# A three-section block kernel: carried states in matmuls of their own, a residual added on TensorE, and reordered work around two normalisations

## The edit

In the SSD stage the states of a pair of heads are multiplied by C in three matmuls of their own (128 x 128, both heads at once) in work bank 2. VectorE multiplies the decay in as it takes the result out; the product of decay and C, and the carried part of the pair's accumulation, are gone. The pair's decay is kept for one head on each half of the partitions. The second pair's carried matmuls stand after strip k = 4, and the next decays are fetched once the eviction is done.

At the start of the gated network three strips run abreast, the fourth is broken up around the two matmul steps of the norm, and three strips get their low part from VectorE. At the end TensorE adds h and the scaled result for five of eight tiles, by two matmuls with the identity, ScalarE copies the sum out, and each tile is stored by itself. In the last head of the recurrence some sums, subtractions and the sigmoid gates of the output change their place.

```diff
 SPREAD_FIRST = [(g, k) for g in range(1, GROUPS) for k in (2, 5) if (g, k) not in ((5, 5), (6, 2))]
-LOCAL = [AT["xo"] + n for n in range(4, 8)]
+LOCAL = [AT["xo"] + n for n in range(4, 8)] + [AT["gu0"] + n for n in range(4, 7)]
+BY_PE = 5
 SUBBED = sorted(DIRECT + LOCAL)
...
-            def strip_pair(j, X, xn):
-
-                for n in (j, j + 1):
+            def strips_abreast(j, count, X, xn):
+
+                for n in range(j, j + count):
                     low_ready(n)
                     pe.wait_ge(bank_free[n % 4], n // 4)
                 for k in range(KT):
                     pe.wait_ge(x_ready, xn[k] + 1)
-                    for s in (j % 4, (j + 1) % 4):
+                    for s in [n % 4 for n in range(j, j + count)]:
                         hi, lo = wh[s][:, k * P:(k + 1) * P], wl[s][:, k * P:(k + 1) * P]
                         mm(bank[s][:, :], hi, tile(X[0], k), start=(k == 0), stop=False)
                         mm(bank[s][:, :], hi, tile(X[1], k), start=False, stop=False)
...
-            def norm_cols(k, done=None, total=None):
+            def norm_cols(k, done=None, total=None, between=None):
...
                 parts = [(total or ssum)] + ([] if done is None else [sq[:, 1, :]])
                 for n, part in enumerate(parts):
                     if n:
+                        if between:
+                            between()
...
             norm_spread(NORM["final"], 1)
             norm_cols(NORM["pre"], total=fsum)
-            strip_pair(AT["dt"], XA, tiles_from("pre"))
...
                     last.then_inc(wk_done[q], 1)
 
+            def pair_carried(g, q):
+
+                w = work_bank(("yc", g, q), 2)
+                pe.wait_ge(sem("g_st"), 2 * g + q + 1)
+                for c in range(1, TT):
+                    last = mm(w[:, c * P:(c + 1) * P], Ss[:, c - 1, :], xfs[g % 2][3][:, c * P:(c + 1) * P],
+                              start=True, stop=True)
+                last.then_inc(wk_done[2], 1)
+
             def pair_out(g, q):
 
                 w = work_bank(("y", g, q), q)
-                pe.wait_ge(sem("g_st"), 2 * g + q + 1)
                 pe.wait_ge(sem("g_cp"), 2 * g + q + 1)
                 for c in range(TT):
                     for hh in range(2):
                         last = mm(w[hh * 64:(hh + 1) * 64, c * P:(c + 1) * P],
                                   xdt[:, c, q * P + hh * 64:q * P + (hh + 1) * 64],
-                                  Mm[:, hh, c * P:(c + 1) * P], start=True, stop=(c == 0))
-                    for hh in range(2 if c else 0):
-                        last = mm(w[hh * 64:(hh + 1) * 64, c * P:(c + 1) * P],
-                                  Ss[:, c - 1, hh * 64:(hh + 1) * 64],
-                                  Ab[:, hh, c * P:(c + 1) * P], start=False, stop=True)
+                                  Mm[:, hh, c * P:(c + 1) * P], start=True, stop=True)
                 last.then_inc(wk_done[q], 1)
 
             def group_sums(g):
...
                             group_sums(g - 1)
                     elif k == 2:
+                        pair_carried(g, 0)
                         pair_out(g, 0)
                     elif k == 3 and g:
                         group_spread(g - 1)
+                    elif k == 4:
+                        pair_carried(g, 1)
                     elif k == 5:
                         pair_out(g, 1)
             strip(AT["gssm"] + 6, XA)
...
             norm_spread(NORM["post"], 3)
             for c, nt in enumerate(CHUNK2):
                 if c == 0:
-                    strip_pair(AT["gu0"], XA, tiles_from("ffn"))
-                    for n in range(2, 2 * nt):
+                    strips_abreast(AT["gu0"], 3, XA, tiles_from("ffn"))
+                    strip_part(AT["gu0"] + 3, XA, range(2), first=True)
+                    norm_cols(NORM["ffn"])
+                    strip_part(AT["gu0"] + 3, XA, range(2, 5))
+                    norm_spread(NORM["ffn"], 4)
+                    strip_part(AT["gu0"] + 3, XA, range(5, KT), last=True)
+                    for n in range(4, 2 * nt):
                         strip(AT["gu0"] + n, XA)
-                        if n == 2:
-                            norm_cols(NORM["ffn"])
-                        elif n == 3:
-                            norm_spread(NORM["ffn"], 4)
                 else:
                     with pe.Fori(0, nt // 2) as i:
                         for u in range(4):
                             strip(AT[f"gu{c}"] + u, XA, i=i)
                 for n in range(KT):
                     strip(AT[f"down{c}"] + n, XB, kts=range(nt), xn=tiles_from(f"g{c}", nt) if n == 0 else None)
-            norm_cols(NORM["ffpost"], SQN["ffpost"] + KT)
+            sums = [work[0], work[1], bank[0], bank[1], bank[2]]
+
+            def old_residual(n):
+
+                if n > 1:
+                    pe.wait_ge(bank_free[n - 2], sum(j % 4 == n - 2 for j in range(NS)))
+                elif used[n]:
+                    pe.wait_ge(wk_free[n], used[n])
+                mm(sums[n][:, :], ident, tile(h, n), start=True, stop=False)
+
+            norm_cols(NORM["ffpost"], SQN["ffpost"] + KT, between=lambda: old_residual(0))
+            old_residual(1)
             norm_spread(NORM["ffpost"], 5)
+            for n in range(BY_PE):
+                if n > 1:
+                    old_residual(n)
+                pe.wait_ge(sem("out_x"), n + 1)
+                mm(sums[n][:, :], ident, tile(acc, n), start=False, stop=True).then_inc(sem("out_sum"), 1)
...
                         .then_inc(raw_ready[u], 16)
             for j in range(NS_FULL, NS):
                 load(j)
-            parts = [(0, 2), (2, 2), (4, 2), (6, 1), (7, 1)]
-            for n, w in parts:
-                sp.wait_ge(sem("result"), n + w)
-                sp.dma_start(outT[:, n * S:(n + w) * S], tile(h, n, w * S)).then_inc(sem("stored"), 16)
-            sp.wait_ge(sem("stored"), 16 * len(parts))
+            def store(n):
+                sp.dma_start(outT[:, n * S:(n + 1) * S], tile(h, n)).then_inc(sem("stored"), 16)
+
+            for n in (0, 1, 2, 5, 3, 6, 4, 7):
+                if n < BY_PE:
+                    sp.wait_ge(sem("result_pe"), n + 1)
+                else:
+                    sp.wait_ge(sem("result"), n - BY_PE + 1)
+                store(n)
+            sp.wait_ge(sem("stored"), 16 * KT)
 
 
         @block.gpsimd
...
                             mem_high(n)
                     fox_refill(t, s)
+            act.wait_ge(sem("gg_raw"), HG)
+            for t in range(HG):
+                act_(tile(hgg, t), tile(hgg, t), ACT.Silu).then_inc(sem("gg_s"), 1)
+            out_sums(HG - 1)
 
...
                 if s == 0:
-                    out_sums(HG - 1)
                     root(NORM["mem"], dst=memrstd, w=NMEM)
...
                 fox_stored(HG - 1, s)
-                if s == 1:
-                    act.wait_ge(sem("gg_raw"), HG)
-                    for t in range(HG):
-                        act_(tile(hgg, t), tile(hgg, t), ACT.Silu).then_inc(sem("gg_s"), 1)
                 for m in MEM_DONE[s - 2] if s > 1 else []:
...
                 if n:
-                    act.wait_ge(wk_done[(n - 1) % 2], uses[("y", (n - 1) // 2, (n - 1) % 2)][1] + 1)
+                    act.wait_ge(sem("g_carried"), n)
                 act.dma_start(Ab[:, :, :], scratch[2 * n:2 * n + 2, :].partition_broadcast(P))\
                     .then_inc(sem("spread"), 16)
...
+                    act.wait_ge(wk_done[(n - 1) % 2], uses[("y", (n - 1) // 2, (n - 1) % 2)][1] + 1)
                 for hh in range(2):
                     for c in range(TT):
                         act_(Mm[:, hh, c * P:(c + 1) * P], Ab[:, hh, c * P:(c + 1) * P], ACT.Relu, scale=-1.0,
                              bias=cols[:, c, hd + hh:hd + hh + 1])
                 act.drain()
                 act_(Mm[:, :, :], Mm[:, :, :], ACT.Exp, scale=-1.0).then_inc(sem("g_exp"), 1)
-                act_(Ab[:, :, :], Ab[:, :, :], ACT.Exp).then_inc(sem("g_exp"), 1)
+                act_(Ab[0:64, 0, P:], Ab[0:64, 0, P:], ACT.Exp)
+                act_(Ab[64:P, 0, P:], Ab[64:P, 1, P:], ACT.Exp).then_inc(sem("g_exp"), 1)
 
             def chunk_ends():
 
...
                     if c == 2:
                         square(tile(acc, n), n, SQN["ffpost"] + n)
             root_cols(NORM["ffpost"])
+            sums = [work[0], work[1], bank[0], bank[1], bank[2]]
+            for n in range(BY_PE):
+                act.wait_ge(sem("out_sum"), n + 1)
+                act_(tile(h, n), sums[n][:, :], ACT.Copy)
+                act.drain().then_inc(sem("result_pe"), 1)
 
 
...
                     fox_strips(t, l)
-                    if t == HG - 1 and l > 5:
-                        for n in range(3 * l - 18, 3 * l - 15):
+                    if t == HG - 1 and l == 6:
+                        for n in range(4):
                             mem_sum(n)
 
                 dve.wait_ge(sem("h_eb"), 2 * t + 1)
```

(71 more changed lines are left out.)

## The computation

```
# first block
h = h + concat(fox_out, rec) @ w_out            # attention and recurrence (hgrn2)
h = h + memory_cross_attention(rmsnorm(h), rmsnorm(mem), ...)
h = h + square(relu(rmsnorm(h) @ w1)) @ w2
x = rmsnorm(h)
# second block; SSD of one head, chunk by chunk
y_diag = einsum("bgcls,bgrcls,bcsgrp->bclgrp", cb, decay_in, xdt)
y_off  = einsum("bclgn,bcgrpn,bgrcl->bclgrp", c_mat, prev, exp(a_cs))
y = y_diag + y_off + x * d_skip
y = rmsnorm_per_group(y * silu(z)) @ out_w
x = x + rms_norm((g_conv * conv_out + g_ssm * ssm_out) @ w_out)
h = rms_norm(x)
f = (silu(h @ w_gate) * (h @ w_up)) @ w_down
x = x + rms_norm(f)
```

## Baseline

| what | value |
|---|---|
| median of 3 executions | 1965.12 us (1964.91 to 1966.58) |
| the profiled execution's own time | 1965.54 us |
| its span | 1963.7 us |
| TensorE matmul busy | 1898.9 us, 97% of the span |
| VectorE, ScalarE busy | 1013.5 us (52%), 1084.8 us (55%) |
| TensorE in 1000 to 1380 us (SSD) | busy 371.86 of 380 us, granted clock 1.00 |
| TensorE's idle time before L759 put down to issue | 11.6 us, 16 times |
| TensorE in 1600 to 1610 us (gated network starts) | busy 8.17 of 10 us, granted clock 0.83 |
| TensorE in 1944 to 1963 us (tail) | busy 4.08 of 19 us, granted clock 0.58 |

### Profiler output for the unedited kernel

One profiled execution on the slowest core, in us unless ns is written; L12 is line 12 of the kernel. 1 busy time (PEld: TensorE's weight loads), 2 busy tenths in 40 slices (PEclk: granted clock), 3 DMA queues, 4 the chain that ended last, 5 costly groups with the idle time before them and its releaser, 6 DMA issues.

```text
span 1963.7 us, 26272 instructions
## 1 busy us (share of the span) xinstructions
PE 1898.9 (97%) x9362; PEld 1565.1 (80%) x9362; DVE 1013.5 (52%) x1639; ACT 1084.8 (55%) x1510; POOL 258.7 (13%) x302
## 2 busy tenths in 40 slices
PE   7999989999999999999989999999999989999996
PEld 6887778877888888878878888888788868888885
DVE  5466655445514132448888877688633263133134
ACT  7555565534433333454578997788564554344342
POOL 0100001100111111111111111111111101111110
PEclk9999989999999999989999999999999989999998
DMA  7854448852888898959777768867879859988884
GB/s 232 182 118 115 122 119 191 199 125 76 207 193 195 192 193 190 198 131 213 175 169 185 175 163 214 203 170 172 218 177 194 182 111 206 194 192 193 194 173 107
DMA packets 94345, 341.56 MB, mean 174 GB/s; under 512 B 10488, under 2 KB 10488, under 8 KB 93984
## 3 DMA queue, kind: packets, MB, share of 16 engines
q0 software_dynamic: 42912, 155.21, 43.8%
q1 hardware_dynamic: 46800, 169.14, 29.5%
q10 hardware_dynamic: 4528, 15.81, 2.2%
HBM read 335.85 MB, written 4.28 MB: 173 GB/s over the span
## 4 chain that ended last, share of the span: by engine, by line
PE 81%; DVE 11%; ACT 3%; DVEq 2%; DMA 2%; issue 2%; ACTq 0%; SPq 0%
PE bank L383 21%; PE bank L384 21%; PE bank L385 21%; DVE ssum L2014 5%; PE bank L492 2%; PE bank L494 2%; PE bank L493 2%; PE work L461 1%; PE work L509 1%; DVE xt L2048 1%; PE bank L398 1%; PE bank L400 1%; PE bank L399 1%; DMA wl<-in_weights 1%; PE work L759 1%
## 5 line engine op out<-in xcount | busy, mean ns | idle before, releaser
L933 ACT ACTIVATE wh<-raw 128x1024 fp32r<-128x1024 f32 x298 | 315.2, 1058 | 603.6 <-PE bank L385 543.8
L383 PE MATMUL bank<-XAh,wh 128*128 128x512 f32 x1408 | 556.2, 395 | 13.3 <-DVE XAl L1542 9.8
L385 PE MATMUL bank<-XAh,wl 128*128 128x512 f32 x1408 | 549.9, 391 | 0.0
L384 PE MATMUL bank<-XAl,wh 128*128 128x512 f32 x1408 | 549.6, 390 | 0.0
L913 POOL DMA_DIRECT2D wl<-in_weights x298 | 258.5, 867 | 1672.1 <-ACT wl L934 1635.6
L383 PEld LDWEIGHTS bank<-XAh,wh 128*128 128x128 f32 x1408 | 265.3, 188 | 72.0 <-issue 15.7
L934 ACT ACTIVATE wl<-raw 128x1024 fp32r<-128x1024 f32 x298 | 310.8, 1043 | 0.0
L385 PEld LDWEIGHTS bank<-XAh,wl 128*128 128x128 f32 x1408 | 265.3, 188 | 56.3
L384 PEld LDWEIGHTS bank<-XAl,wh 128*128 128x128 f32 x1408 | 265.5, 189 | 54.2 <-issue 0.7
L383 PE MATMUL bank<-XBh,wh 128*128 128x512 f32 x720 | 282.2, 392 | 0.4 <-DVE wl L1489 0.4
L385 PE MATMUL bank<-XBh,wl 128*128 128x512 f32 x720 | 280.6, 390 | 0.0
(11 more groups left out here) (343 smaller groups left out, 2093.5 us busy)
## 6 DMA issues: line engine op xcount, KB each, us to landing
raw<-in_weights SPq DMA_DIRECT2D x294, 512.0 KB, 6.7
wl<-in_weights POOLq DMA_DIRECT2D x290, 512.0 KB, 7.9
arena<-scratch ACTq DMA_DIRECT2D x20, 512.0 KB, 5.4
wraw<-in_weights SPq DMA_DIRECT2D x12, 512.0 KB, 7.5
raw<-in_weights SPq DMA_DIRECT2D x8, 384.0 KB, 4.1
wl<-in_weights POOLq DMA_DIRECT2D x8, 384.0 KB, 5.9
h<-in_xT SPq DMA_DIRECT2D x4, 512.0 KB, 8.0
spill<-cst ACTq DMA_DIRECT2D x8, 256.0 KB, 6.8
```

Of the source, the lines that this page charges most:

```text
L383: mm(bank[s][:, 0:w], hi, tile(X[0], k, w), start=(n == 0), stop=False)
L384: mm(bank[s][:, 0:w], hi, tile(X[1], k, w), start=False, stop=False)
L385: last = mm(bank[s][:, 0:w], lo, tile(X[0], k, w), start=False, stop=(n == len(kts) - 1))
L933: act_(wh[j % 4][:, :], raw[a % 2][:, :], ACT.Copy)
```

## A guess before measuring

TensorE was taken to bound the kernel nearly everywhere. Savings of 7 (SSD), 5 (gated network), 3 (first block) and 1 us (tail) summed to 16 us, hence 1949 us, range 1940 to 1960.

## On the chip

The kernel now needs 0.78% less time.

| | before | after |
|---|---|---|
| median of 4 executions on one chip | 1965.01 us (1963.64 to 1966.58) | 1949.72 us (1949.24 to 1950.38) |
| ratio after / before, with its 95% interval | | 0.9922 [0.9905, 0.9939] |
| span of the profiled execution | 1963.7 us | 1948.6 us |
| TensorE matmul busy | 1898.9 us | 1900.3 us |
| VectorE, ScalarE busy | 1013.5 us, 1084.8 us | 1017.2 us, 1088.4 us |

The kernel is 0.8% faster, 15.3 us by the medians. The forecast was 1949 us. The sum came out, its terms did not: one profiled execution of each kernel is cut here at the same instructions, in us between them. The last four columns of numbers are the SSD stage (first turn of x to the last spread of a group), the stretch from there to the spread ahead of the gated network, the gated network to the last strip matmul, and the tail. The other rows are kernels that come further down.

What follows compares the result with a forecast made beforehand.

Steps and rivals of the forecast that it cites:

- SSD, 7 us saved: SSD stage: fewer, full-width carried matmuls save 7 us, the ended products wait 5.7, extra strip breaks cost 5.6; net 7 saved.
- The break of the strip stream, 5.6 us: SSD stage: the second pair's carried matmuls break the strips once more in eight groups, 0.7 us each, costing 5.6 us.
- The wait for the products, 5.7 us: SSD stage: the products lose the multiplication of decay and C, so TensorE's whole 5.7 us wait was counted as gone.
- the way to a slower kernel: SSD stage: VectorE falls behind inside groups, 2.3 us in each of 16 pairs, costing 37 us, about 1986; slower had chance 0.05.
- First block, 3 us: First block: the longest wait for a normalisation, 3.4 us, should go; 3 us counted, since other steps move back.
- Gated network, 5 us: Gated network's start: a third strip fills gaps and the norm comes a strip earlier, against waits of 6.3 and 1.8 us; 5 saved.
- Tail, 1 us: Tail: VectorE's chain some 3.4 us shorter, but sums on TensorE take 2 us each at half clock; 1 us saved.

## Looking back

### Why the prediction was right, and where it was wrong

The time was forecast at 1949 us (1940 to 1960) and measured at 1949.72, but of the four terms of the sum one had the wrong sign and two were a third of what was measured. The main cause of the gain is the reordering in the first block: made alone, it gave a ratio to before of 0.995 [0.9933, 0.9966], 9.8 us where the whole change gave 15.3. Gated network and tail add 5.0 and 3.3 us by the trace, and the SSD part takes 5.0 away.

- **SSD, 7 us saved: wrong, it lost 5.0 us.** The step that failed is the price of the carried matmuls: 96 records of full width were to replace 192 of half width at 12.1 us against 19.1, by busy time. Busy time by line counts the overlap of two lines twice: the 16 pairs took 26.9 us before, where the busy times of their output part and their carried part add up to 42.4. The half-width matmuls of the two heads go to the two halves of the output partitions, and their records start two at a time, 6 to 7 ns apart; the work of one pair of heads, carried part and all, held up the strips for 2.00 us before and 2.02 us after. The Trainium skill says under "TensorEngine Tiling (Array Packing)", Tiling Modes, that tiles "operate independently" and that different tiles can run weight loads and matmuls in parallel; the trace agrees, with twelve half-width records in about 0.65 us.
- **The break of the strip stream, 5.6 us: did not exist.** It was priced by 11.6 us of idle time before the pair's output. In the trace these 11.6 us belong to the weight loads; the matmuls stood idle 5.7 us there, and that is the wait for the products. In a second pair without a wait the carried matmuls hold the strips up for 0.59 us, matmuls included, and the pair's output for 1.12 us; together that is 1.71 us, where the one break before was 1.77. This error hid 5.6 of the 7 us above.
- **The wait for the products, 5.7 us: went, to 0.7, and came back elsewhere.** What the forecast gave as the way to a slower kernel, that VectorE falls behind inside a group, is what happened, but it cost 8.4 us in the turns of x, 6.4 of it waiting and most of the rest a lower clock behind the longest wait, and not the 37 it was given. VectorE takes the carried part between the product and the depthwise taps, so the taps, and y's eviction behind them, come later, and the next group's turn waits for y's bank. With y taken after the first half of the taps the SSD stage fell from 400.8 to 394.2 us; with the old form put back it took 395.5.
- **First block, 3 us: a third of what came.** When only the one normalisation was moved, TensorE was 3.1 us ahead at the last attention score of the block, so that wait was worth what it was given. The forecast left out the second wait, 3.8 us for a low part that stood behind four gates and two table loads on ScalarE, and the clock: TensorE ran at 0.72 and 0.60 in the ten microseconds from 245 us and at 0.66 from 280, and at 1.00 in the same stretches after. The Trainium skill, "TensorE: Matmul & The Clock Gate", Part 1, has it that "the default state is throttled, and activity releases the throttle"; the trace agrees, as the clock fell where TensorE had waited and was 1.00 again from 255 and from 285 us, under steady matmuls. How much of the 9 us is clock and how much waiting is estimated from the trace alone.
- **Gated network, 5 us: right.** Made alone it gave 0.9972 [0.9962, 0.9981], 5.5 us, for the reason given: the third strip fills the time between tiles (1.5 us of waiting went), and the norm is done before a bank is needed (1.8 us), where before a stretch at a clock of 0.66 followed.
- **Tail, 1 us: 3.3 came.** That VectorE's chain would be 3.4 us shorter was nearly right: behind the spread it takes 8.8 us where it took 11.8. The size of the sums on TensorE was wrong: 2 us each at half clock were assumed, and 0.86 us was measured, so they did not hold the chain up. The matmuls with the old residual fill the gaps between the norm's steps, so the clock stays up and the spread took 0.91 us in place of 2.06; with them moved behind the spread it took 2.05, and even then TensorE's steps took 0.86 us each from the second on.

That these errors cancel is chance: 12 us too much for SSD, against 8 us too little for first block and tail and 2.8 us in stretches that the change does not touch.

### What to carry to other kernels

Price matmuls by the delay that they put between the instructions around them, not by the busy time of their line: here half-width records to different partitions ran together, and joining them saved nothing. Before an idle time is priced, see whether it is that of the matmuls or of the weight loads. When an eviction gains a step, look for the next user of the bank, and put that eviction ahead of work that nobody waits for. A wait on TensorE can cost more than its row of the waits says, as a stretch at lower clock can follow it.

### What the runs showed that was not expected

- Of the 15.1 us between the two spans, 2.8 lie outside all the changed stages. Of these, 1.6 go with the clock: in the stretch between the SSD stage and the gated network, TensorE has the same wait of 2.0 us in all eight kernels traced, before, after and the six experiments. Behind it the granted clock was 0.83 over ten microseconds in three of them (before among them), where the stretch took 183.4 us, and 1.00 in the other five (after among them), where it took 181.8. What decides between the two was not tried.
- Two identity matmuls that fill a gap early, and that the kernel needs anyway, are worth 1.9 us of the tail: with them behind the spread it took 18.5 us in place of 16.6. That is the lower clock and their own later place together.
